# A streaming encoder layer on eight cores: staged input rows, one array of constants, two score slots for the first tile, and gates between the convolution blocks

## What was changed

- Rows of x are loaded twice. For the first norm they come through two staging buffers of 128 rows (`xst`); for the residual they go into the one buffer `xbuf`, when y of the tile before has been stored from it. For tile 0 the residual buffer serves both.
- Gains, convolution weights, far bias and the convolution state of the samples come in one array of 68 columns (`small`), by one load. The convolution states of all streams are copied to `keep` and go out in one store at the end.
- The copy of the unchanged cache rows is issued in body 3. The near bias is prepared behind the values of tile 0.
- Tile 0's attention has two score slots, the second of which is two banks of the dense work, which has the other two in body -1; its steps are S, N, T, V one position apart.
- The units and segments of the convolution and of the gates alternate: conv0, g0, conv1, g1 and so on.
- The next tile's rows are turned at merge steps 0, 2, 4 and 6, and all q projections stand behind the merge.
- Keys and values to be stored have four buffers in place of two.

The core of the diff:

```diff
         for c in range(4):
-            out += [("cc", c), ("ch", c), ("cb", c)]
-        out += [("g", m) for m in range(16)]
+            out += [("cc", c), ("ch", c), ("cb", c)] + [("g", m) for m in range(4 * c, 4 * c + 4)]
...
     if t < 0:
-        for k in range(34):
+        for k in range(35):
             p = min(last, (k * 27) // 32)
-            if 1 <= k <= 32:
-                at[p] += [("N", k - 1), ("T", k - 1)]
-            if k < 32:
-                at[p].append(("S", k))
-            if k >= 2:
-                at[p].append(("V", k - 2))
+            at[p] += [(name, k - d) for d, name in enumerate("SNTV") if 0 <= k - d < 32]
         return at
...
-        st = [sbt(f"stq{i}", [128, 512], F32) for i in range(2)]
+        st = [sbt(f"stq{i}", [128, 512], F32) for i in range(4)]
...
 
-        dense = [pst(f"ps{i}", 512) for i in range(4)]
-        psf = [d[0] for d in dense]
-        psb = [d[1] for d in dense]
-        psS, _ = pst("psS", 1024)
+        psd_h = es.enter_context(nc.psum_tensor("psd", [128, 2048], F32))
+        psd_b = psd_h.bitcast(BF16)
+        psf = [TT(psd_h, [128, 2048], 512 * i) for i in range(4)]
+        psb = [TT(psd_b, [128, 4096], 1024 * i) for i in range(4)]
+        psS = [pst("psS", 1024)[0], psf[2]]
...
+        def slot(t, k):
+
+            return psS[k % 2 if t == 0 else 0]
+
...
+            c = {"pe": 0, "bank": 0, "banks": 2}
...
+                ps = slot(g.t, k)
+                open_bank(("S", k % 2 if g.t == 0 else 0), (s_ex, UB[g.t] + k + 1))
...
-                        turn_tokens(0, t + 1, m)
-                    if nx and m >= 4:
-                        wu = weights(t, "q")
-                        if m == 4:
-                            e.wait_ge(s_xT[0], 4 * (t + 1) + nx.subs)
-                        features(wu, 0, (m - 4) * 128, nx, xT0, 8, (s_q, 4 * (t + 1) + m - 3), "q", t + 1, m - 4)
+                    if nx and m % 2 == 0 and m // 2 < nx.subs:
+                        turn_tokens(0, t + 1, m // 2)
                 if nx:
+                    wu = weights(t, "q")
+                    e.wait_ge(s_xT[0], 4 * (t + 1) + nx.subs)
+                    for m in range(4):
+                        features(wu, 0, m * 128, nx, xT0, 8, (s_q, 4 * (t + 1) + m + 1), "q", t + 1, m)
                     free(t, "q")
                     wu = weights(t, "k")
                     for m in range(4):
...
+                if t < 0:
+                    held[2] = held[3] = (s_ex, 32)
+                    c["banks"] = 4
 
         def scalar_program(e):
-            for (dst, src) in ((ks, ck), (vs, cv)):
-                e.dma_start(out=bass.AP(dst, 0, [[KVR * AD, SB], [1, (KVR - SL) * AD]]),
-                            in_=bass.AP(src, SL * AD, [[KVR * AD, SB], [1, (KVR - SL) * AD]])).then_inc(d_roll, 16)
+            def x_of(norm, t, sub):
...
             def squares(norm, t, sub):
                 g = geos[t]
-                if norm == 0:
-                    e.wait_ge(d_x[g.par], 16 * (t // 2 + 1))
+                if norm == 0 and t == 0:
+                    e.wait_ge(d_x[sub], 16)
...
+                        e.activation(out=pr[k % 2].ap(c0, [[1, w]]), in_=slot(g.t, k).ap(c0, [[1, w]]), func=AF.Exp,
                                      bias=nmx.ap(k % 2, [[1, 1]]), accum_out=rs.ap(k % 2, [[1, 1]])).then_inc(s_ex)
...
                 g = geos[t] if t >= 0 else None
                 nx = geos[t + 1] if t + 1 < NT else None
+                if t == 3:
+                    for (dst, src) in ((ks, ck), (vs, cv)):
+                        e.dma_start(out=bass.AP(dst, 0, [[KVR * AD, SB], [1, (KVR - SL) * AD]]),
+                                    in_=bass.AP(src, SL * AD, [[KVR * AD, SB], [1, (KVR - SL) * AD]])
+                                    ).then_inc(d_roll, 16)
                 if nx:
...
-                    if t + 2 < NT and f in (19, 21, 23, 25) and (f - 19) // 2 < geos[t + 2].subs:
-                        squares(0, t + 2, (f - 19) // 2)
-                    if t + 2 < NT and f in (21, 23, 25, 27) and (f - 21) // 2 < geos[t + 2].subs:
-                        normalize(0, t + 2, (f - 21) // 2)
+                    if t + 2 < NT and f in (6, 10, 20, 23) and (6, 10, 20, 23).index(f) < geos[t + 2].subs:
+                        squares(0, t + 2, (6, 10, 20, 23).index(f))
+                    if t + 2 < NT and f in (8, 12, 22, 25) and (8, 12, 22, 25).index(f) < geos[t + 2].subs:
...
-            e.memset(psS.ap(0, [[1, 64]], p0=64, pn=64), MASKV)
-            e.wait_ge(d_cst, 16 * NCST)
...
-            e.wait_ge(s_dset, 3)
+            e.memset(psS[0].ap(0, [[1, 64]], p0=64, pn=64), MASKV)
+            e.wait_ge(d_cst, 16)
+
+            def near_bias():
+
+                e.wait_ge(d_bias, 16)
+                for h in range(NH):
+                    ins = e.tensor_scalar(out=bias.ap(h * 256, [[1, 256]]), in0=bias.ap(h * 256, [[1, 256]]),
+                                          scalar1=cst.ap(28 + h, [[1, 1]]), scalar2=None, op0=ALU.subtract)
+                ins.then_inc(s_dset)
+                e.wait_ge(s_dset, 2)
+                e.memset(bias.ap(192, [[256, NH], [1, 64]], pn=64), MASKV).then_inc(s_dset)
+                e.wait_ge(s_dset, 3)
 
...
                             src = bank("wo", t, sub, hf)
-                            xap = xbuf[g.par].ap(sub * 1024 + hf * 512, [[1, 512]])
+                            xap = xbuf.ap(sub * 1024 + hf * 512, [[1, 512]])
+                            if hf == 0:
+                                e.wait_ge(d_x[sub], 16 * (t + 1))
                             e.scalar_tensor_tensor(out=xap, in0=src.ap(0, [[1, 512]]), scalar=0.5, in1=xap,
...
                     elif seg[0] == "cc":
                         cb = seg[1]
-                        u = ubuf[cb]
+                        W2 = nx.L + 2
                         if nx.prompt and nx.ti == 0:
-                            if t >= 0:
-                                e.wait_ge(d_cs, 16 * 4 * nx.seq)
-                            e.memset(u.ap(0, [[1, 2]]), 0.0).then_inc(s_halo)
+                            ins = e.memset(ubuf.ap(528 * cb, [[1, 2]]), 0.0)
                         elif nx.prompt:
-                            e.tensor_copy(out=u.ap(0, [[1, 2]]), in_=u.ap(512, [[1, 2]])).then_inc(s_halo)
+                            ins = e.tensor_copy(out=ubuf.ap(528 * cb, [[1, 2]]), in_=ubuf.ap(528 * cb + 512, [[1, 2]]))
                         else:
-                            e.wait_ge(d_u, 16 * 16)
+                            ins = e.tensor_copy(out=ubuf.ap(528 * cb, [[W2, SB], [1, 2]]),
+                                                in_=cst.ap(36 + 8 * cb, [[2, SB], [1, 2]]))
+                        ins.then_inc(s_halo)
...
+                        if nx.storing:
+                            k0 = 8 * nx.seq + 2 * cb if nx.prompt else 32 + 8 * cb
+                            e.tensor_copy(out=keep.ap(k0, [[2, ns], [1, 2]]),
+                                          in_=ubuf.ap(u0 + L, [[W2, ns], [1, 2]])).then_inc(s_keep)
...
                                         in1=sb[cb % 2].ap(0, [[1, nx.n]]), op=ALU.mult).then_inc(s_cv)
                     steps(t, pos)
                     f = pos - (len(SEGS[t]) - 28)
-                    if nx and g and f in (3, 4, 5, 6) and f - 3 < g.subs:
...
                     for sub in range(g.subs):
                         root(1, t, sub)
-                elif kind == "conv0" and g:
+                if kind == "g0" and g:
                     for sub in range(g.subs):
                         root(2, t, sub)
-                elif kind == "g2" and t + 2 < NT:
-                    for sub in range(geos[t + 2].subs):
+                if kind in ("g0", "g1", "g2", "conv3") and t + 2 < NT:
+                    sub = ("g0", "g1", "g2", "conv3").index(kind)
+                    if sub < geos[t + 2].subs:
                         root(0, t + 2, sub)
...
         def sync_program(e):
-            stores = {"cs": 0}
+            def x_rows(t, sub):
+                g = geos[t]
+                if g.prompt:
+                    return bass.AP(xp, (g.seq * SEQ + g.ti * 512 + sub * 128) * D, [[D, 128], [1, D]])
+                return bass.AP(xs, sub * 128 * D, [[D, 128], [1, D]])
 
             def load_x(t):
-                g = geos[t]
-                if t >= 2:
-                    for sub in range(4):
-                        e.wait_ge(d_y[g.par][sub], 16 * (t // 2))
-                if g.prompt:
-                    src = bass.AP(xp, (g.seq * SEQ + g.ti * 512) * D, [[D, 128], [128 * D, 4], [1, D]])
-                else:
-                    src = bass.AP(xs, 0, [[D, 128], [128 * D, 2], [1, D]])
-                e.dma_start(out=xbuf[g.par].ap(0, [[1024, g.subs], [1, 1024]]), in_=src).then_inc(d_x[g.par], 16)
+                for sub in range(geos[t].subs):
+                    if t >= 1:
+                        e.wait_ge(d_y[sub], 16 * t)
```

(106 more changed lines are left out.)

116 lines of the change are left out of this document (50 added, 66 removed).

## The computation

```python
def mixer(xn, conv_prefix, attn_fn, w_in, w_conv, w_conv_out, w_attn_out, w_out):
    proj = xn @ w_in
    cb, cc, ch, q, k, v, ga, gb = jnp.split(proj, splits, axis=-1)
    cv, conv_state = causal_conv(cc * ch, conv_prefix, w_conv)   # depthwise, width 3
    ya = (cb * cv) @ w_conv_out
    o, new_k, new_v = attn_fn(heads(q), heads(k), heads(v))      # own chunk of 64 and the 8 before, biased
    yb = o.reshape(B, L, ATT_DIM) @ w_attn_out
    merged = jax.nn.sigmoid(ga) * ya + jax.nn.sigmoid(gb) * yb
    return merged @ w_out, conv_state, new_k, new_v

def trunk(x, ...):
    m, cs, nk, nv = mixer(rmsnorm(x, g_mix[l]), ...)
    x = x + m
    x = x + (silu(rmsnorm(x, g_ffn) @ w1) * (rmsnorm(x, g_ffn) @ w3)) @ w2
    return rmsnorm(x, g_final), cs, nk, nv
```

## Where the time went without the edit

| | us |
|---|---|
| median of 3 runs (fastest to slowest) | 4805.22 (4803.68 to 5084.65) |
| the profiled execution, its own time | 4790.76 |
| its span | 4789.2 |
| TensorE busy | 4320.7 (90%) |
| VectorE / ScalarE busy | 2256.3 / 1585.9 |
| first use of x (ends ScalarE's wait for the load) | 68.95 |
| first projection matmul | 135.05 |
| TensorE's wait for normalized probabilities, 160 to 320 us | 44.9 |
| TensorE's wait for weights from the bf16 copy, whole span | 37.7, in 3 times |
| SyncE's issue of the 16 sample convolution states, from 4635.85 | 42.98 |
| DMA share from 1500 to 4500 us | 0.41 |

### One profiled run, no edit

The page is one execution under the profiler, slowest core; times in us unless marked ns, Lnnn a source line. Parts: engine busy times, 40 slices in busy tenths (PEclk is TensorE's granted clock), DMA queues, the critical chain, the costliest instruction groups (busy, mean ns, idle before and its releaser), DMA issues.

```text
span 4789.2 us, 73759 instructions; the slowest of 8 cores (4736.5 to 4789.2 us)
## 1 busy us (share of the span) xinstructions
PE 4320.7 (90%) x24088; PEld 2043.3 (43%) x24088; DVE 2256.3 (47%) x4175; ACT 1585.9 (33%) x3019; POOL 385.6 (8%) x610
## 2 busy tenths in 40 slices
PE   0689999898999999898999999898999999899877
PEld 0234444344444444344444444344444444344344
DVE  0345455354545455354545455354545555355432
ACT  0133333233233433333333433333233333333221
POOL 0010100101010000101010010101010010101000
PEclk8799999999999999999999999999999999999998
DMA  5457776555343434335343433335443433435567
GB/s 123 106 124 155 173 179 170 150 146 150 135 162 121 155 124 150 119 113 152 132 151 129 156 124 134 135 115 137 144 160 124 153 125 122 155 103 145 158 120 185
DMA packets 128274, 672.25 MB, mean 140 GB/s; under 512 B 28216, under 2 KB 32312, under 8 KB 67768
## 3 DMA queue, kind: packets, MB, share of 16 engines
q1 hardware_dynamic: 114496, 592.82, 38.3%
q0 software_dynamic: 13296, 67.38, 8.3%
q10 hardware_dynamic: 120, 7.34, 0.4%
HBM read 658.80 MB, written 83.39 MB: 155 GB/s over the span
## 4 chain that ended last, share of the span: by engine, by line
PE 79%; DVE 5%; DMA 5%; issue 4%; SPq 4%; ACT 3%; POOL 0%; DVEq 0%; ACTq 0%; POOLq 0%
PE ps L371 47%; PE ps L378 21%; PE psS L396 4%; PE psO L436 4%; PE psT L415 2%; DMA xbuf<-xp 2%; SPq L1062 1%; PE ps L386 1%; SPq L1063 1%; SPq L1056 1%; ACT pr L633 1%; DVE xT L736 1%; DMA kp<-stq 1%; ACT pT L641 1%; DVE xbuf L744 1%
## 5 line engine op out<-in xcount | busy, mean ns | idle before, releaser
L371 PE MATMUL ps<-xT,wring 128*128 128x512 bf16 (+1 forms) x10880 | 2475.7, 378 | 147.9 <-DVE xT L736 67.1
L371 PEld LDWEIGHTS ps<-xT,wring 128*128 128x128 bf16 x10880 | 1006.7, 99 | 1304.8 <-issue 255.5
L378 PE MATMUL ps<-wring,arena 128*128 128x512 bf16 x2904 | 676.5, 380 | 8.3 <-DVE arena L843 8.3
L633 ACT ACTIVATE pr<-psS,nmx 128x640 bf16<-128x640 f32 (+5 forms) x528 | 385.5, 730 | 803.5 <-DVE nmx L760 695.6
L641 ACT ACTIVATE pT<-psT 128x640 bf16<-128x640 bf16 (+4 forms) x512 | 326.0, 637 | 576.4 <-PE psT L415 567.5
L839 DVE SCALAR_TENSOR_TENSOR sa<-sa,ps 128x512 f32<-128x512 f32 (+1 forms) x374 | 251.4, 672 | 547.5 <-ACT sa L690 421.7
L757 DVE TENSOR_TENSOR psS<-psS,bias 128x256 f32<-128x256 f32 (+1 forms) x512 | 216.0, 422 | 490.4 <-PE psS L396 480.9
L378 PE MATMUL ps<-wring,xT 128*128 128x512 bf16 x1728 | 396.3, 387 | 24.2 <-ACT stq L621 21.3
L690 ACT ACTIVATE sa<-ps 128x512 f32<-128x512 f32 (+1 forms) x374 | 218.1, 583 | 569.0 <-PE ps L371 498.9
L760 DVE TENSOR_REDUCE nmx<-psS 128x1 f32<-128x640 f32 (+4 forms) x512 | 379.6, 741 | 54.4 <-DVE psS L757 1.9
L378 PEld LDWEIGHTS ps<-wring,arena 128*128 128x128 bf16 x2904 | 261.1, 98 | 317.5 <-issue 31.1
(11 more groups left out here) (69 smaller groups left out, 2598.2 us busy)
## 6 DMA issues: line engine op xcount, KB each, us to landing
wring<-wsc SPq DMA_DIRECT2D x390, 1024.0 KB, 5.8
wring<-wsc SPq DMA_DIRECT2D x91, 768.0 KB, 4.3
wring<-wt POOLq DMA_DIRECT2D x52, 1024.0 KB, 9.7
xbuf<-xp SPq DMA_DIRECT2D x16, 2048.0 KB, 13.5
yp<-xbuf SPq DMA_DIRECT2D x64, 512.0 KB, 8.6
wsc<-wring SPq DMA_DIRECT2D x26, 1024.0 KB, 8.8
wring<-wt POOLq DMA_DIRECT2D x11, 768.0 KB, 7.0
wsc<-wring SPq DMA_DIRECT2D x6, 768.0 KB, 8.5
```

Source lines behind the costliest of these rows:

```text
L371: ins = e.matmul(psf[b].ap(0, [[1, g.n]]), lhsT=wu(k0 + kc, c0, 128), rhs=rhs.ap(kc * 512, [[1, g.n]]), start=(kc == 0), stop=(kc == nk - 1))
L378: ins = e.matmul(psf[b].ap(0, [[1, 512]]), lhsT=lhs.ap((k0 + kc) * 512 + sub * 128, [[1, 128]]), rhs=wu(kc, 0, 512), start=(first and kc = ...
L633: e.activation(out=pr[k % 2].ap(c0, [[1, w]]), in_=psS.ap(c0, [[1, w]]), func=AF.Exp, bias=nmx.ap(k % 2, [[1, 1]]), accum_out=rs.ap(k % 2, ...
```

## Expected

TensorE was taken to bound the kernel, busy 4320.7 of 4789.2 us, leaving roughly 469 us idle. Terms of -90, -25, -75, -45 and -20 sum to -255 us; forecast 4550 us, range 4490 to 4620.

## Measured

The edit saved 5.8% of the run time.

The changed kernel takes 4528.65 us (median of 4 runs, fastest 4526.79). Runs of the kernel before beside it gave 4803.68 us at the fastest. The ratio of the undisturbed runs is 0.9425, with a 95% interval of 0.9397 to 0.9452: 5.75% faster. (All programs here, the experiments too, also have executions in which the cores of a die run at a lower granted clock; the ratios leave them out, beside them the fastest time is given, and bodies are read where the clock wasn't lowered.)

The account below looks back on a forecast made before the run.

Parts of the forecast that it names:

- The start: Up to the first projection: one constants row, x first, bias work and copy moved; from 135.0 to about 45 us, -90.
- the copy moved to body 3: Part of the start's -90 us: the cache copy leaves the start, where x landed beside it at 69; no cost in body 3.
- DMA 41% busy in the middle, at no cost: Middle of the kernel: x is read twice, with the DMA 41% busy there, at no cost.
- Tile 0: From 160 to 308 us, 44.9 us waiting for probabilities: two score slots overlap bias and maximum with next scores, -25 us.
- Storing tiles: Four storing tiles, waits for store slots, evicted values, turned probabilities: four slots, staged x, no small stores, -75 us.
- The end: Last stretch, where 43 us of element-wise stores block the weight queue: one store at the end, -45 us.
- Elsewhere: Other stretches: gates between convolution blocks and transposes at every second merge step even out VectorE, -20 us.
- One residual buffer: Each body waits for stores, then x's reload: 15 us per body, 240 given back, about 4840 us; thought unlikely, slower 0.01.

## Review

### Why the prediction was right or wrong

**The main causes: four store buffers, and a start without the copy of the cache rows.** Two groups of stretches carry most of the gain of some 257 us. The four bodies that start a storing tile became 92.8 us shorter, of which 67.0 come back when two buffers for keys and values to be stored stand in place of four. The first projection came at 132.3 us before and comes at 41.3 now, 91 us earlier. With the copy alone put back at the start it comes at 127.0 us, with the small element-wise loads alone at 58.6, and with both at 132.3. But the copy costs 35 us in body 3, where it is now, so that its move is worth about 51 us and not 86. The order of tile 0's attention steps is worth 33.

**The start: the size was right and the reason wrong.** I forecast -90 us and it was -91, which is luck as far as the reason goes: whatever held the start, the change took it away. I blamed the tiny loads that hold SyncE's queue, 63 and 48 us for two entries, and gave the copy half a sentence. The step that failed is taking the length of a queue entry for its own cost. Without the copy the entries in the same places keep the queue for 20.5 and 16.0 us, and the whole set costs 17 us. They were slow because their packets, like those of x, had to get past the copy. One thing differs between the two kernels: before, x came in one transfer and had landed at 68.9 us, and TensorE waited 55 us more for what VectorE does behind the small loads; with the copy put back into the changed kernel, x itself comes in four pieces, the last at 118 us. What the copy alone costs with x in one transfer was not tried.

What makes the copy so bad is its shape. It moved 7.34 MB in 64 KB packets (2.42 us each, the median in the trace) with four streams as outer dimension. With it at the start, pieces of x landed up to 30 us apart and the DMA's mean busy share was 0.25 of 16 engines from 80 to 108 us, which is four engines' worth. The single transfers of that trace say the same: never more than four of the 64 KB packets are under way at once. From 81 to 108 us they show 34 packets of the copy, 32 rows of x of 4 KB and 32 pieces of 8 KB of the weight casts, by turns, and the next packet of the copy starts on an engine 3.19 us after the one before. A piece of x is 128 rows, 8 for each of 16 engines, and 8 turns of 3.19 us are 25.5 us of the 28 between the second piece and the third. With 16 chunks of 57 KB outermost the first projection came at 89.6 us, and with 2 KB rows and 448 of them outermost at 54.1 us, for the same bytes. The Trainium skill ("DMA: Bandwidth & Descriptors", "Why a DMA increments its semaphore by 16 and not by 1") says that a DMA lies on the largest number of engines up to 16 that divides the slowest dimension of both its sides; by that the copy lay on 4 engines before and on 16 in the other two shapes. The busy share of 0.25 agrees, and so do the packets under way at once, 4 at most before and 16 at most with the chunks of 57 KB. The same page of the Trainium skill ("Queues, rings and completion order") says that each engine takes turns between its queues, a packet at a time, and that such a packet is typically 9 to 17 descriptors. The turns are there in this trace, but they were shorter: one transfer of each queue, as the 34, 32 and 32 above show.

**Body 3: a cost that the sum left out.** The sum had "the copy moved to body 3" only as a gain. That is the second step that failed: a term put at nothing. Body 3 went from 249.9 to 281.9 us, and with the copy back at the start it takes 246.9, so the moved copy costs 35 us where it is now. The DMA is less than half busy over that body, as the first row below shows, but it is the same four-stream copy in large packets, and the weight loads land late beside it as x did at the start. Another shape of the copy was not tried in this place. Busy time of the kernel after in body 3, from 1006 us, and in body 7, its like, from 2091 us (PE, PEld, DVE, ACT, POOL; clock, DMA share, GB/s), and TensorE's waits in body 3:

```profile
1006.00:1289.00 283.00, 246.93 (x1233) 110.51 (x1257) 123.89 (x249) 81.61 (x178) 20.72 (x32) 0.94 0.47 162
...
2091.00:2338.00 247.00, 240.25 (x1234) 108.95 (x1257) 124.06 (x249) 81.61 (x178) 20.89 (x32) 1.00 0.44 156
```

```profile
PE psd L365 <- DMA wring<-wsc: 15.6, 1, 15.6
PE psd L372 <- DMA wring<-wsc: 14.8, 2, 9.4
```

The waits are 30.4 us. The rest fits TensorE at a lower granted clock (0.58 to 0.82 in the 20 us stretches from 1040 to 1100 us, 1.00 from there on): it is busy for 246.93 us here and for 240.25 in body 7, with the same work. The weight loads of 1 MB issued from 1006 to 1060 us, and those of body 7 (count, KB each, median us to landing):

```profile
wring<-wsc SPq DMA_DIRECT2D x4, 1024.0 KB, 53.5
...
wring<-wsc SPq DMA_DIRECT2D x26, 1024.0 KB, 4.9
```

The forecast's "DMA 41% busy in the middle, at no cost" held for the rows of x that are read twice (512 KB in 4 KB pieces), not for this copy.

**Tile 0: -25 forecast, -33 measured, and not by what I named.** I gave it to the two score slots. With one slot and all four banks for dense work the stretch from the first projection to the first merge took 133.6 us against 131.6, but with the old order of the steps and both slots 164.2, where it had been 165.0. In the old order TensorE turns the probabilities of a step at the same position at which VectorE normalizes them, and waits for each (44.5 us in 28 waits); with scores, normalizing, turning and values one position apart it has a dense segment in between. The wait of 44.9 us for probabilities that I had in hand, and booked for the slots, is about order, not about room; in the changed kernel 1.3 us of it are left in this stretch.

**Storing tiles: the mechanism was right in its larger part, the size too small.** I forecast -75 from full store slots, from values evicted late and from probabilities turned late, and from x behind small stores; -92.8 was measured. Two store buffers give back 67.0 of it. The small stores alone, put back with x staged ahead of them, gave back at most 1.6 us in any of the four bodies; staging itself was not undone. Of the 25.8 us that are left, some 10 are what the bodies without stores gained too, and the rest was not traced. I had left out that a stall costs more than its length. In body 6 of the kernel before (busy time as above, 20 us each):

```profile
1978.00:1998.00 20.00, 14.23 (x61) 6.25 (x62) 4.45 (x7) 7.45 (x11) 2.37 (x6) 0.83 0.29 98
1998.00:2018.00 20.00, 7.40 (x56) 3.87 (x54) 7.10 (x8) 4.65 (x8) 0.79 (x2) 0.84 0.61 211
2018.00:2038.00 20.00, 19.85 (x98) 8.48 (x97) 10.32 (x20) 6.25 (x12) 0.00 (x0) 0.91 0.15 53
```

TensorE is busy for 14.2 and 7.4 of 20 us, and in the next 20, when it is busy again, it still has 0.91 of its 2.4 GHz. The mean clock of the body was 0.96 before and is 0.99 now. On the profiled cores this body lost 23 us of TensorE's waits and 7.9 us of its busy time (273.08 to 265.23), where body 5, its neighbour without stores, lost 2.5 (259.15 to 256.61). I estimate from this that the clock gave back some 5 us in this body.

**The end: right in kind, too large.** I forecast -45 from one store at the end in place of the small stores that block the queue of the weights; -35.8 was measured in bodies 15 and 16. The small stores of the convolution states, put back, gave back 27.5 us there. They kept SyncE's queue for 21.9 us there, against 43 before; what kept them longer before wasn't tried. The loads of the sample states, 8.85 us of the queue in body 15, weren't put back.

**Elsewhere: right in size, its parts not tested.** I forecast -20 from gates between the convolution blocks and from rows turned at every second merge step; the eight bodies without stores or a copy gave 20.9 us together, 2.2 to 3.0 each. Which of the gates' new place and the later queries does it was not tried.

**One residual buffer** was the forecast's way to a slower kernel, 15 us per body. It costs nothing that the trace shows: apart from body 3, only body 1 became longer, by 2.8 us, and behind the start no wait of any engine in the trace ends with a load of x.

The total, 4550 us forecast against 4528.65, is closer than its parts deserve: a missed cost of 32 us in body 3 was offset by gains that were larger than forecast in tile 0 and the storing tiles, and that is luck.

### What to carry to other kernels

Don't read a long entry in a DMA queue as the cost of that transfer: look at what else was in flight, above all one bulk copy from HBM to HBM with few outer rows and large packets, and give such a copy an outer dimension that is a multiple of 16 and smaller packets before you move it elsewhere. Here it cost 86 us at the start, 73 of which its shape gave back, and moving it away as it was brought a cost of 35 us elsewhere. In rows of 2 KB at the start it cost 13 us there and nothing in body 3. That was the fastest kernel of all that were run (4503.34 us), by these two stretches 22 us shorter than the changed one. When a chain crosses three engines, put each of its stages one dense segment behind the last; that was worth 33 us where a second buffer was worth 2.

### What was not expected of the hardware

- A copy of 7.34 MB delayed transfers of the other queues by 86 us (the last piece of x landed at 118.2 us in place of 32.5, medians over the cores) at a mean DMA busy share that fell to 0.25. Cut in 2 KB rows it delayed them by 9 us (41.5 us).
- A 57 KB packet took 5.10 us (median) when the copy was spread wider, and a 64 KB packet 2.42 us when it was not: the wider copy was slower by the packet and faster in all, landing at 58 us in place of after 113.
- A price of small packets lies in the issue: the second half of the copy in 2 KB rows kept ScalarE's queue for 41.02 us, in place of 0.64 us for the 64 KB one.
